# A one-core hybrid encoder layer: three pairs of split weight buffers and four raw ones, in place of four and three

## Chip, cores and metric

The kernel runs on one core of one Trainium2 chip. The metric is the device time of one launch in microseconds; lower is better. The engines are named as in the profile: PE is TensorE, PEld its weight load, DVE VectorE, ACT ScalarE, POOL GpSimd, SP the engine whose queue issues the DMAs.

## What is computed

One layer of a streaming encoder over 320 tokens (256 prompt, 64 sample), model width 2048, all in float32. The parts of the reference that matter:

```python
x = x + 0.5 * _swiglu(_rmsnorm(x, ffn1_norm), w_gate, w_up, w_down)      # d_ff 5632
z = _rmsnorm(x, mix_norm) @ w_in                                           # S5 input, MLA latents, memory query, gates
y_ssm: S5 scan, gelu, then  y_ssm * sigmoid(y_ssm @ ssm_w_glu + b)
y_mla: 16 heads, scores -> softmax -> values, keys and values from a 512-wide latent
y_mem: 4 heads over 256 memory tokens
merged = g_ssm * (y_ssm @ w_br_ssm) + g_mla * (y_mla @ w_br_mla) + g_mem * (y_mem @ w_br_mem)
x = x + merged @ w_out
x = x + 0.5 * _swiglu(_rmsnorm(x, ffn2_norm), w_gate, w_up, w_down)
```

Nearly all of the work is products of 320 token columns with float32 weights that are read from memory once.

## The kernel before

The token columns stay in SBUF, features on the partitions. The weights stream through in 848 numbered chunks of mostly 256 rows by 512 columns (128x1024 on chip, 512 KB). The numbering fixes the order for every engine: 0 to 15 memory keys and values, 16 to 279 FFN 1 (`CH_FFN1`), 280 to 335 the input projection (`CH_Z`), 336 to 383 four attention passes of 12 chunks (`CH_MLA`: the memory pass and three MLA passes, which also attend with the heads before them), 384 to 391 the GLU of the S5 branch (`CH_GLU`, with the last four MLA heads beside it), 392 to 583 gates, branches and output projection (`CH_MERGE`), 584 to 847 FFN 2 (`CH_FFN2`).

Each float32 product is made of three products in the PE's rounded format. For a chunk c four engines do one step each, and each engine goes through its own instruction stream strictly in order:

- SP, `load` (L401): the DMA into `raw[c % RAW]`, once POOL has split chunk c - RAW (`w_lo`).
- ACT, `round_w` (L408): `whi`, the rounded part, a copy of `raw` into buffer c % SPL, once the DMA has landed and PE has finished chunk c - SPL (`w_used`).
- POOL, `split_w` (L416): `wlo`, the rest, raw minus `whi`, in one instruction or in four.
- PE, `in_groups` (L426): 24 matmuls for a full chunk, 8 each with `whi` and the activations' high part (L462, L486, L500), `whi` and their low part (L463, L487, L501), and `wlo` (L464, L488, L502), which waits for `w_lo`.

ACT and DVE also do everything else, between their steps for the weights. On ACT, in the order of the code, these stand between roundings:

- at the start, the scaling of the memory tokens (`scale_h("mem")`, L777): one pair of tiles ahead of each of the first eight roundings; DVE then splits them (L1469), squares and sums them, and writes `mkT` (L1548), which frees the PSUM banks for FFN 1;
- in the input projection, `drain(w)` (L912): the copy of a finished window out of PSUM, after the rounding of its successor's third chunk; PE's next window waits for it. After the last chunks' roundings the square root for the kv norm (L793, `root("kv")`), then the loads of the past keys and the first memory softmax;
- in each attention pass of 12 chunks (`mla_rounds`), the softmaxes of heads 0 to 3 (L943) ahead of the roundings of chunks 4, 6, 9 and 11. PE computes the scores (L1273) of a head ahead of its own chunks 0, 2, 5 and 7 and waits there for the softmax of the head before (`exp_ready`), turns the probabilities (L1289) and multiplies them with the values (L1298);
- in the GLU, the lines shown below. PE's scores stand ahead of its chunks 384, 385, 386 and 387; ahead of chunk 388 it waits for the first two sigmoids of the first window;

```python
                for c in range(8):
                    if c in (4, 5, 6, 7):
                        softmax(MLA_ATT, mla_p[(c - 4) % 2], AT_MLA + 12 + c - 4)
                    if c == 7:
                        e.wait_ge(lat_out, 32)
                        glu_gate(0)
                    round_w(e, CH_GLU + c, 2 * WIN)
                    if c >= 4:
                        scale_h("mix2", x, G_MIX, 2 * c - 8, 2 * c - 6)
                for c in range(3):
                    round_w(e, CH_MERGE + c, 2 * WIN)
                glu_gate(1)
```

- at the head of the merge DVE makes the branch operands (`u`, `yshi`, `yslo`, `yahi`, `yalo`, L1490 and L2016 to L2022) from tiles of 128x2560 and 128x5120.

Of the kernel before, what the change touches and what calls it, by code (L numbers as in the profile page):

```python
# [48 lines left out]
BLKS = B_P + 1 + B_S  # L49
OP_QP, OP_TZ, OP_EE, OP_DEC = 2 * S_IT * 128, 4 * S_IT * 128, 5 * S_IT * 128, 5 * S_IT * 128 + 2 * S_IT * BLKS  # L50
OP_COLS = OP_DEC + S_IT * BLKS
RAW, SPL = 3, 4


G_FFN1, G_MIX, G_FFN2, G_FIN, G_MEM, G_Q, G_KV, G_BGLU, G_D = 0, 16, 32, 48, 64, 80, 86, 90, 98
# [2109 lines left out]
```

## Time and profile before

| | us |
|---|---|
| median of three runs | 3107.88 |
| lowest and highest | 3106.55, 3111.03 |
| the profiled execution | 3110.03 |
| its span in the trace | 3108.2 |
| PE busy | 3046.3 (98%) |
| PEld busy | 3013.5 (97%) |
| DVE busy | 1125.3 (36%) |
| ACT busy | 1089.4 (35%) |
| POOL busy | 2128.6 (68%) |
| DMA | 471.90 MB, mean 152 GB/s |

The granted TensorE clock is 0.995 of full speed on average over the span. Matmuls are pipelined and their ends modelled: a matmul of 320 columns is listed with some 0.31 us, but the next one starts 0.15 us after it, which is how the chain of waits shows them. The span is 1.8 us shorter than the execution's time.

### The profile page before, as it was taken

Reading aid. Unit: us, or ns where it says so; the run is one execution under the profiler, and the core shown is the slowest. Engines: PE = TensorE matmul, PEld = TensorE weight load, DVE = VectorE, ACT = ScalarE, POOL = GpSimd, SP = SyncE. Lnnn points to the kernel's source line nnn. Section 1 sums busy time; section 2 is a strip of 40 time slices with the busy share of each in tenths; the row PEclk is TensorE's granted clock in tenths of the full one; section 3 lists DMA queues with packets and bytes.
Section 4 is the critical chain, followed back from the end, with each engine's and each line's share of the span. In section 5 each row is a group of like instructions: output and inputs, shape, how many; then the busy total and the mean of one; then the engine's idle time right before and its main releaser. Section 6 shows DMA issues by size and latency. Waiting matters only on the chain.

```text
span 3108.2 us, 52169 instructions
## 1 busy us (share of the span) xinstructions
PE 3046.3 (98%) x20534; PEld 3013.5 (97%) x20534; DVE 1125.3 (36%) x2022; ACT 1089.4 (35%) x1400; POOL 2128.6 (68%) x1385
## 2 busy tenths in 40 slices
PE   7999999999999999999999999999999999999997
PEld 6999999999999999899999999999999999999997
DVE  7645344344422567755702121115122222122214
ACT  5433334333333433333433333334333333333332
POOL 9876666666666767654776666766766666666664
PEclk9999999999999999999999999999999999999998
DMA  6555555555555554333355455554554555555543
GB/s 209 175 155 167 168 154 170 169 171 172 168 168 159 173 206 134 98 93 96 112 159 150 145 154 150 150 149 142 157 149 149 149 149 148 150 150 150 150 149 108
DMA packets 243459, 471.90 MB, mean 152 GB/s; under 512 B 14800, under 2 KB 35856, under 8 KB 241296
## 3 DMA queue, kind: packets, MB, share of 16 engines
q1 hardware_dynamic: 241040, 455.81, 48.5%
q10 hardware_dynamic: 2304, 14.47, 1.3%
q8 instruction: 83, 1.36, 0.2%
q14 instruction: 32, 0.26, 0.0%
HBM read 451.28 MB, written 18.94 MB: 151 GB/s over the span
## 4 chain that ended last, share of the span: by engine, by line
PE 91%; DVE 5%; POOL 2%; DMA 1%; issue 1%; ACT 1%; SPq 0%; DVEq 0%; ACTq 0%; POOLq 0%
PE banks L464 27%; PE banks L462 27%; PE banks L463 27%; POOL wlo L422 2%; PE banks L486 1%; PE banks L488 1%; PE banks L487 1%; PE banks L1273 1%; PE banks L1298 1%; DMA raw<-i_w_in 1%; DVE elh L1490 1%; DVE hlo L1469 0%; PE banks L500 0%; PE banks L501 0%; PE banks L502 0%
## 5 line engine op out<-in xcount | busy, mean ns | idle before, releaser
L422 POOL TENSOR_TENSOR wlo<-raw,whi 128x1024 fp32r<-128x1024 f32 (+6 forms) x1352 | 2100.6, 1573 | 942.8 <-ACT whi L414 941.8
L414 ACT ACTIVATE whi<-raw 128x1024 fp32r<-128x1024 f32 (+4 forms) x848 | 868.1, 1027 | 1830.2 <-PE banks L464 1447.0
L462 PE MATMUL banks<-hhi,whi 128*128 128x320 f32 (+1 forms) x4008 | 1188.2, 310 | 19.7 <-DVE hlo L1469 11.1
L463 PE MATMUL banks<-hlo,whi 128*128 128x320 f32 (+1 forms) x4008 | 1184.4, 309 | 0.0
L462 PEld LDWEIGHTS banks<-hhi,whi 128*128 128x128 f32 x4008 | 755.3, 188 | 21.8 <-issue 12.8
L463 PEld LDWEIGHTS banks<-hlo,whi 128*128 128x128 f32 x4008 | 755.2, 188 | 0.5 <-issue 0.2
L464 PE MATMUL banks<-hhi,wlo 128*128 128x320 f32 (+1 forms) x4008 | 682.5, 309 | 5.6 <-POOL wlo L422 5.6
L464 PEld LDWEIGHTS banks<-hhi,wlo 128*128 128x128 f32 x4008 | 610.7, 188 | 8.1 <-POOL wlo L422 7.9
L462 PE MATMUL banks<-phi,whi 128*128 128x320 f32 x1408 | 416.5, 309 | 2.0 <-DVE silu_g L1703 2.0
L463 PE MATMUL banks<-plo,whi 128*128 128x320 f32 x1408 | 416.4, 309 | 0.0
L1680 DVE SCALAR_TENSOR_TENSOR x<-banks,x 128x320 f32<-128x320 f32 x416 | 175.2, 484 | 521.8 <-PE banks L464 521.8
L462 PEld LDWEIGHTS banks<-phi,whi 128*128 128x128 f32 x1408 | 264.3, 188 | 2.2 <-issue 2.2
L463 PEld LDWEIGHTS banks<-plo,whi 128*128 128x128 f32 x1408 | 264.2, 188 | 0.0
L464 PE MATMUL banks<-phi,wlo 128*128 128x320 f32 x1408 | 242.2, 309 | 0.0
L464 PEld LDWEIGHTS banks<-phi,wlo 128*128 128x128 f32 x1408 | 215.5, 188 | 0.0
L1720 DVE TENSOR_TENSOR banks<-banks,silu_g 128x320 f32<-128x320 f32 x88 | 43.3, 492 | 398.8 <-PE banks L464 398.8
L1703 DVE TENSOR_TENSOR silu_g<-banks,rstd 128x320 f32<-128x320 f32 x88 | 37.1, 484 | 350.9 <-PE banks L464 349.7
L2029 DVE TENSOR_TENSOR gate<-banks,rstd_mix 128x320 f32<-128x320 f32 x48 | 20.2, 483 | 273.8 <-PE banks L464 273.8
L462 PE MATMUL banks<-mhi,whi 128*128 128x320 f32 x256 | 75.9, 310 | 0.1
L463 PE MATMUL banks<-yalo,whi 128*128 128x320 f32 x256 | 75.8, 309 | 0.0
L462 PE MATMUL banks<-yahi,whi 128*128 128x320 f32 x256 | 75.8, 309 | 0.0
L463 PE MATMUL banks<-mlo,whi 128*128 128x320 f32 x256 | 75.7, 309 | 0.0
(290 smaller groups left out, 2645.2 us busy)
## 6 DMA issues: line engine op xcount, KB each, us to landing
raw<-i_ffn_w_gate SPq DMA_DIRECT2D x176, 512.0 KB, 3.7
raw<-i_ffn_w_up SPq DMA_DIRECT2D x176, 512.0 KB, 3.7
raw<-i_ffn_w_down SPq DMA_DIRECT2D x176, 512.0 KB, 3.9
raw<-i_w_in SPq DMA_DIRECT2D x136, 512.0 KB, 3.7
raw<-i_w_post SPq DMA_DIRECT2D x80, 512.0 KB, 4.0
s_operators<-op ACTq DMA_DIRECT2D x8, 1254.0 KB, 5.6
op<-s_operators SPq DMA_DIRECT2D x8, 1254.0 KB, 6.0
raw<-i_w_uq SPq DMA_DIRECT2D x16, 384.0 KB, 3.2
```

Of the source, the lines that this page charges most:

```text
L414: e.activation(whi[:, c % SPL, 0:size], raw[:, slot, 0:size], ACT.Copy).then_inc(w_hi, 1)
L422: ins = e.tensor_tensor(wlo[:, c % SPL, s], raw[:, c % RAW, s], whi[:, c % SPL, s].bitcast(F32), ALU.subtract)
L462: e.matmul(out, wh[:, q, s], ahi[:, k + q, 0:cols], start=first and q == 0, stop=False)
L463: return e.matmul(out, wh[:, q, s], alo[:, k + q, 0:cols], start=False, stop=False)
L464: ins = e.matmul(out, wl[:, q, s], ahi[:, k + q, 0:cols], start=False, stop=last and q == n - 1)
L486: e.matmul(out, wh[:, q, s], ahi[:, k + q, 0:cols], start=first and q == 0, stop=False)
L487: return e.matmul(out, wh[:, q, s], alo[:, k + q, 0:cols], start=False, stop=False)
L488: ins = e.matmul(out, wl[:, q, s], ahi[:, k + q, 0:cols], start=False, stop=last and q == n - 1)
L1273: ins = e.matmul(banks[:, bank, col:col + nk], a, b, start=n_ == 0, stop=n_ == len(ops) - 1)
L1680: ins = e.scalar_tensor_tensor(out=x[:, 4 * w + m], in0=banks[:, 4 * half + m, 0:N], scalar=scale, in1=x[:, 4 * w + m], op0=ALU.mult, op1= ...
L1703: ins = e.tensor_tensor(silu_g[:, m], banks[:, m, 0:N], rstd[:], ALU.mult)
L1720: e.tensor_tensor(o, o, silu_g[:, m], ALU.mult).then_inc(prod_set, 1)
```

## The change

Only the two buffer counts change; the number of raw-buffer semaphores, the buffer indices c % RAW and c % SPL, and the waits of `load` and `round_w` follow from them, in the straight code and in the loops.

```diff
@@ -49,7 +49,7 @@
-RAW, SPL = 3, 4
+RAW, SPL = 4, 3
```

One raw buffer takes 4 KB per partition and one pair of split buffers 8 KB, so all that lies behind them in SBUF moves down by 4 KB.

## Rows read from the trace of the kernel before

**Rows 1.** Page, part 1: busy time, share of the span and instructions of each engine.
```profile
PE 3046.3 (98%) x20534; PEld 3013.5 (97%) x20534; DVE 1125.3 (36%) x2022; ACT 1089.4 (35%) x1400; POOL 2128.6 (68%) x1385
```

**Rows 2.** Waits, whole span: engine line waited for: us in total, times, longest.
```profile
ACT whi L414 <- PE banks L464: 1447.0, 612, 6.9
```

**Rows 3.** Timeline of ACT, FFN 1: start, us, instruction [idle before <- releaser].
```profile
348.29 1.06 ACT L414 ACTIVATE whi<-raw 128x1024 fp32r<-128x1024 f32 x1 [2.46 <-PE banks L464]
```

**Rows 4.** Chain of waits (start, us, what), POOL timeline, windows row; first 95 us.
```profile
22.24 3.64 DMA raw<-i_w_mem_k
...
26.87 0.90 ACT hhi L777 x2
...
68.29 1.15 DVE mkT L1548
...
94.74 1.17 PE banks L464 x8
...
89.94 1.32 POOL L422 TENSOR_TENSOR wlo<-raw,whi 128x256 fp32r<-128x256 f32 x1
...
30.00:75.00 45.00, 36.06 (x182) 30.28 (x181) 43.87 (x52) 21.68 (x32) 45.00 (x51) 0.96 0.67 210
```

**Rows 5.** Timeline of ACT, input projection.
```profile
1203.16 1.06 ACT L414 ACTIVATE whi<-raw 128x1024 fp32r<-128x1024 f32 x1 [3.18 <-PE banks L464]
1208.23 1.24 ACT L912 ACTIVATE ckvT<-banks 128x1280 f32<-128x1280 f32 x1 [4.01 <-PE banks L464]
```

**Rows 6.** Timeline of ACT, end of the input projection.
```profile
1241.69 0.53 ACT L414 ACTIVATE whi<-raw 128x384 fp32r<-128x384 f32 x1 [6.89 <-PE banks L464]
1245.27 0.47 ACT L793 ACTIVATE rstd_kv<-mean 128x320 f32<-128x320 f32 x1 [3.05 <-DVE mean L1450]
```

**Rows 7.** Chain of waits and timeline of ACT, first MLA pass.
```profile
1326.21 0.55 PE banks L1289 x5
...
1328.08 1.96 PE banks L1273 x12
...
1324.97 0.37 ACT L943 ACTIVATE mla_p<-banks,stats 128x128 f32<-128x128 f32 x1 [2.26 <-DVE stats L1810]
...
1326.42 1.06 ACT L414 ACTIVATE whi<-raw 128x1024 fp32r<-128x1024 f32 x1
```

**Rows 8.** Timeline of ACT, GLU.
```profile
1468.64 1.06 ACT L414 ACTIVATE whi<-raw 128x1024 fp32r<-128x1024 f32 x1 [0.73 <-PE banks L488]
1469.60 1.90 ACT L777 ACTIVATE hhi<-x,gains 128x320 fp32r<-128x320 f32 x4
...
1486.03 0.37 ACT L943 ACTIVATE mla_p<-banks,stats 128x128 f32<-128x128 f32 x1 [1.37 <-DVE stats L1810]
...
...
1488.78 1.78 ACT L987 ACTIVATE sgl<-banks,gains 128x320 f32<-128x320 f32 x4
```

**Rows 9.** Chain of waits, GLU: PE's scores (L1273) and value products (L1298).
```profile
1468.54 1.96 PE banks L1273 x12
...
1475.61 2.02 PE banks L1273 x12
...
1488.83 1.05 PE banks L1298 x8
```

**Rows 10.** Chain of waits and one windows row, head of the merge.
```profile
1511.84 30.28 POOL wlo L422 x6
...
1536.00:1544.00 8.00, 6.94 (x47) 6.68 (x46) 5.46 (x5) 2.22 (x2) 8.00 (x2) 1.00 0.27 69
```

**Rows 11.** Windows: stretch, us, busy of PE, PEld, DVE, ACT, POOL, PEclk, DMA, GB/s.
```profile
1230.60:1235.20 4.60, 0.30 (x3) 0.04 (x1) 4.54 (x6) 1.18 (x2) 4.60 (x5) 0.97 0.51 130
1235.30:1238.30 3.00, 3.00 (x7) 2.21 (x8) 3.00 (x2) 0.00 (x0) 3.00 (x3) 0.50 0.00 0
248.00:250.30 2.30, 0.35 (x3) 0.09 (x2) 2.16 (x7) 1.88 (x9) 0.00 (x0) 1.00 0.00 0
250.30:254.00 3.70, 3.70 (x25) 3.70 (x26) 1.46 (x4) 3.67 (x7) 1.15 (x1) 1.00 0.00 0
```

## What the change should do, predicted before it ran

> **What bounds the kernel now.** I read the page first: PE is busy in 98% of the span [rows 1]. Then the totals of waits: ACT's roundings wait 1447 us for PE, 612 times [rows 2]. The feed stands idle until PE gives a buffer back, so PE paces nearly everything. One chunk of an FFN shows it: the rounding takes 1.06 us after 2.46 us of idle time that PE ends, 3.52 us in all [rows 3]. That is PE's time for the 24 matmuls of a chunk, and no number of buffers changes it. What can change is where PE waits, so I then followed the chain of waits through the places where it leaves PE: the start, the input projection's end, the attention passes, the GLU and the head of the merge.
>
> **What the change does to the feed.** With SPL buffer pairs, ACT may round chunk c when PE has finished chunk c-SPL: now c-4, then c-3. With RAW raw buffers, SP may load chunk c when POOL has split c-RAW: now c-3, then c-4. RAW + SPL stays 7, so in steady state SP issues each load at the same moment as now; the lead moves from split to raw chunks. In the FFNs the rounding moves 3.52 us later, from a lead of three chunks less the rounding (10.56 - 0.26 - 1.06, about 9.2 us) to 5.7 us: nothing waits, price 0. The cover is that lead, and it is gone where ACT has over 5.7 us of other work between two roundings; in the FFN bodies' rows ACT's idle time before each rounding is like that of [rows 3]. No instruction is added or removed. DMA transfers keep their sizes.
>
> The risk lies in ACT's queue, which is in order. A rounding that waits for PE holds back everything behind it. Where ACT's next step is one that PE itself waits for, the later rounding puts ACT's whole step behind PE's last chunk. I take such places in order.
>
> **1. Start: a gain.** ACT scales mem tiles between roundings; the rounding of chunk 6 waits for its load, which is issued at 22.24 us and takes 3.64 us, so the last scaling starts only at 26.87 us, and the DVE chain behind it (a row of squares and S5 constants) runs without a break to the mkT write, which ends at 69.44 us (68.29 + 1.15) and lets PE start the FFN [rows 4]. With four raw buffers this load goes out one split earlier (about 3.2 us), and the rounding is then held by PE's chunk 3 at about 23.4 us: 2.5 us earlier. The PE stall of 3.7 us before the FFN shrinks by as much, and the clock may then not fall (1.6 us, see 6). But POOL has no idle time at all between 30 and 75 us, and at chunk 22 its split ends at 91.26 (89.94 + 1.32) while PE takes it up at 94.74 [rows 4], and POOL itself doesn't come sooner. With the 0.16 us that the chain view sets a matmul late, PE's margin there is 3.3 us. So the gain is at most 3.3 us; I take -3.3, bounds 0 and -4.1 (2.5 + 1.6, were POOL no limit).
>
> **2. End of the input projection: +1.7 us.** ACT copies a finished window out of PSUM (at 1208.23) and PE waits for that before the next window. Now the rounding ahead of it is long done, at 1203.16 [rows 5]. With three pairs it waits for the same last chunk as the copy does and then goes first with its 1.06 us: +1.0. Chunk 338's rounding, now at 1241.69 and 3.6 us ahead of the square root at 1245.27 [rows 6], moves 3.5 us to the end of chunk 335 and then stands right ahead of it: between 0 and the 0.5 us that it takes, 0.4 taken. The rounding of 339 ahead of the first softmax: 0.3. Bounds 1.0 and 3.
>
> **3. MLA passes: +2.0 us.** In each of three passes, head 3's scores on PE wait for head 2's softmax on ACT. After PE's chunk 353 come a turn at 1326.21 and a short chunk; the scores start at 1328.08, 1.87 us later [rows 7]. With three pairs the rounding of 356 waits for 353's end: 0.1 for the signal, 0.96 from the rounding's start to the next one's (as in step 4), and a softmax of 1.45 (1324.97 to 1326.42 [rows 7]) make 2.51. That is 0.65 late, three times. Bounds 0 and 4.
>
> **4. GLU: +14.8 us.** Here the same happens four times in a row. The turn of a rounding on ACT is 0.96 us (1468.64 to 1469.60 [rows 8]). (a) Softmax 0 stands behind the rounding of chunk 387, which waits for 383 now and for 384 after the change. PE starts scores 1 at 1468.54, right at 384's end [rows 9]; then it waits 0.1 + 0.96 + 1.45 = 2.5 us. (b) Softmax 1 stands behind the rounding of 388 and four scalings of hhi (1.90 us; their turn on ACT is 1.87). From 385's end ACT needs 0.1 + 0.96 + 1.87 + 1.45 = 4.4 us, while PE has one product of 1.05 us: +3.3. (c) The same for scores 2 to 3: +3.3. (d) Before chunk 388 PE waits for the first two sigmoids, which ACT does after softmax 3: from softmax 3's start it is 2.75 us to the sigmoids (1486.03 to 1488.78 [rows 8], a table load among it), and two of the four take half of 1.78, 0.9. From 387's end: 0.1 + 0.96 + 1.87 + 2.75 + 0.9 = 6.6 us against 1.05 of PE work (1488.83 on [rows 9]): +5.6. Sum 14.8 (2.5 + 3.3 + 3.3 + 5.6, rounded up). The price of (d) holds because nothing else on PE can go first. Bounds: 10 if the scalings run in less, 18 if a split on POOL slows DVE's normalising.
>
> **5. Second sigmoids and the head of the merge: +3.5 us.** The rounding of 394 goes behind chunk 391, and four sigmoids (1.78 us [rows 8]) follow it; PE's gate window waits. Now the first two are done beforehand: +1.9. Then DVE works on 128x2560 and 128x5120 tiles beside the splits: six splits take 30.28 us, 5 us each, and PE, which lives on its lead, is idle for 1.06 us where the sixth ends, at 1542.12 [rows 10]. With one pair less, POOL enters that stretch one split behind: the sixth in line is chunk 400, not 401. PE wants it 3.52 us sooner, is itself 1.9 us later by then, and so waits 1.06 + 3.52 - 1.9 = 2.7 us: +1.6. Bounds 0 and 5. The Trainium skill (SBUF — State Buffer, on the shared port pair of VectorE and GpSimd) says that the pair is locked for a whole instruction and not shared. By that rule the turn-taking is exact and the sum is +1.6; if the two shared bandwidth the splits would only be slow in proportion, and it would be about +3.
>
> **6. Clock: +5.1 us.** After 4.6 us in which PE was busy for 0.30, the granted clock was 0.50, that is 1.2 GHz, over the next 3 us; after 2.3 us with 0.35 busy it stayed at 1.00, 2.4 GHz [rows 11]. Three us at half speed lose 1.5 us of work; with the edges I take 1.7 each. Stalls (b), (c) and (d) are 3.3 to 5.6 us: three times 1.7. (a) and the merge stall lie between the two rows; bounds 0 and 8.5.
>
> The other places cost near nothing: the merge's gate sigmoids wait for DVE anyway; the S5 section is paced by its operator loads; at FFN2's head chunk 587 has a lead of 2 us and loses it: +0.3.
>
> **Sum.** -3.3 + 1.7 + 2.0 + 14.8 + 3.5 + 5.1 + 0.3 = +24.1 us on the profiled execution (3110.0 us, span 3108.2). The median shown, 3107.9, is 2.1 us less; I keep the difference and predict 3132.
>
> **Rivals.** (A) The waits don't add up: ACT's step behind a rounding is hidden by a reserve I misread, as when PE's beside-work is really ready to run in another order. For it: PE's trace shows almost no idle time in the GLU now. Against: that is just what a schedule with no reserve looks like, with scores 1 starting at 384's end. It leaves steps 1, 2 and part of 3: 3107.9 + 1 = 3109, within 0.2%. 4%. The Trainium skill's general advice (Trainium Kernel Development and Optimization, Best Practices) is to double-buffer, and says no more than that; by it three pairs are as good as four and this rival is the answer. No row here settles it beforehand.
> (B) The other side: the start's gain (-3.3) is real and, in addition, each place where a rounding waits for DMA (the S5 section, the first chunks of a phase) gains from the fourth raw buffer, up to 3.4 us in the input projection, while ACT's blocks cost under 2 us. It wins from the point where step 4 is under 5 us; it gives 3107.9 - 7 = 3101. Against it: in the S5 section SP's loads stand behind the operator loads, which wait for PE's S5 steps and not for a raw buffer. 4%.
> (C) Only the direct waits cost, the clock holds and (d) is partly covered: 3107.9 - 3.3 + 1.7 + 2 + 9 = 3117. 13%.
> (D) The stretch beside DVE breaks its turn-taking and loses another split or two, and the clock falls five times or more: 3107.9 + 24 + 5 + 9 = 3146. 9%.
> My forecast: 70%, 3125 to 3141 by its own bounds. The range 3115 to 3145 takes in (C) and most of (D).
>
> A measurement of this kernel can tell about 0.2% (6 us) from no change. Faster 0.04 (B); same 0.05 (A and a sliver of C); slower 0.91.
>
> **What would show it.** The chain of waits between 1462 and 1525 us should name ACT (softmax, sgl) three or four times, with PE idle ahead of scores in the GLU by 2.5, 3.3, 3.3 and 5.6 us; ACT's roundings in the FFN should start 3.5 us later against PE with no PE stall; the FFN should start some 3 us sooner; the second granted-clock falls should stand behind the stalls in the GLU. If PE shows no stall there, step 4 is wrong and with it the forecast.

## The result

The changed kernel takes 3143.9 us (median of four runs, 3142.0 to 3146.9), the kernel before 3107.3 us (median of four, 3106.6 to 3111.0). The ratio is 1.0114, with a 95% interval of 1.0101 to 1.0126: 36.6 us slower. The profiled executions are 3142.02 and 3110.03 us, with spans of 3140.0 and 3108.2 us, so the traces account for 31.8 us; the rest lies in which executions were profiled, one below its median and one above. All places below are read from these two traces.

First the totals of the profile after, to be laid beside [rows 1] and [rows 2] (page, part 1; then one row of the totals of waits: us in total, times, longest).

```profile
PE 3058.2 (97%) x20534; PEld 3024.1 (96%) x20534; DVE 1122.5 (36%) x2022; ACT 1093.0 (35%) x1400; POOL 2130.0 (68%) x1385
```

```profile
ACT whi L414 <- PE banks L464: 1746.3, 727, 6.5
```

ACT now waits 1746 us for PE, 300 us more than in [rows 2], and nearly all of that costs nothing. DVE, ACT and POOL run the same numbers of instructions, and their busy times differ by at most 3.6 us. PE's busy time has grown by 12 us for the same 20534 matmuls: part of the loss is not waiting, but matmuls that ran slower. The mean granted clock over the span is 0.990 against 0.995. That counts half clock while PE stands idle too, which costs nothing. Up to the end of chunk 847 the trace after has 34.7 us in which PE is busy at half clock, the trace before 13.3 us. Half of each, 17.4 and 6.7 us, is lost; the difference, 10.7 us, is a third of the 31.8.

Where the time went, by PE's arrival at the first matmul of a chunk in both timelines (after minus before, us):

| chunk | before | after | difference | what lies between |
|---|---|---|---|---|
| 17, FFN 1 | 74.64 | 70.60 | -4.04 | start |
| 67 | 253.92 | 254.20 | +0.28 | first FFN block |
| 280, input projection | 1024.96 | 1025.24 | +0.28 | FFN 1 |
| 285 | 1049.05 | 1046.89 | -2.16 | head of the projection |
| 336, attention | 1250.93 | 1249.43 | -1.50 | rest of the projection |
| 384, GLU | 1464.72 | 1466.91 | +2.19 | attention passes |
| 391, last of the GLU | 1502.08 | 1526.51 | +24.43 | four late steps of ACT |
| 393, merge | 1510.43 | 1538.25 | +27.82 | second sigmoids |
| 402 | 1543.43 | 1574.10 | +30.67 | splits beside DVE's large tiles |
| 588, FFN 2 | 2170.49 | 2202.30 | +31.81 | head of FFN 2 |
| 847, last | 3083.25 | 3115.06 | +31.81 | FFN 2 |

**FFNs.** The steady state is as forecast. ACT's rounding in FFN 1 (timeline of ACT) is the row of [rows 3] to the hundredth, still held by PE alone, only with one chunk less between it and its use.

```profile
345.06 1.06 ACT L414 ACTIVATE whi<-raw 128x1024 fp32r<-128x1024 f32 x1 [2.46 <-PE banks L464]
```

**GLU.** The chain of waits (start, us, what), to be laid beside [rows 9]. PE's last matmuls of chunk 384, 385 and 387 (L488) are each followed by ACT's rounding and then by the step that PE waits for:

```profile
1470.15 0.60 PE banks L488 x4
1470.83 1.06 ACT whi L414
1471.91 0.91 ACT mla_p L943 x4
1472.84 0.52 ACT mla_p L943 x2
1473.39 2.23 PE banks L1273 x12
...
1478.51 1.19 PE banks L488 x8
1479.78 1.06 ACT whi L414
1480.84 1.81 ACT hhi L777 x4
1482.67 0.91 ACT mla_p L943 x4
1483.60 0.52 ACT mla_p L943 x2
1484.16 2.88 PE banks L1273 x12
...
1505.17 0.60 PE banks L488 x4
1505.86 1.06 ACT whi L414
...
1510.20 1.28 ACT L987
1511.49 0.95 ACT sgl L987 x2
1512.49 0.63 PE banks L486
```

Scores 1 start at 1473.39, 2.6 us after chunk 384 has ended (1470.15 + 0.60). Scores 2 start at 1484.16: chunk 385 ends at 1479.70, a value product of 1.05 us follows [rows 9], so PE stands for 3.4 us. Scores 3 repeat that, 3.4 us (PE idle from 1493.1 to 1496.54). Chunk 388 starts at 1512.49, after 387's end at 1505.77 and again a product: 5.7 us. The forecast had 2.5, 3.3, 3.3 and 5.6.

**Clock.** What PE did in each idle stretch and behind it (windows: stretch, us, busy of PE, PEld, DVE, ACT, POOL, PEclk, DMA, GB/s), as in [rows 11]:

```profile
244.40:248.20 3.80, 0.20 (x2) 0.00 (x0) 3.63 (x11) 1.80 (x8) 0.00 (x0) 0.78 0.01 3
248.30:252.30 4.00, 3.99 (x15) 4.00 (x16) 1.47 (x4) 3.96 (x7) 1.45 (x1) 0.50 0.00 0
1205.50:1208.00 2.50, 0.24 (x2) 0.00 (x0) 0.00 (x0) 2.16 (x2) 1.03 (x2) 1.00 0.64 210
1209.10:1212.50 3.40, 3.40 (x15) 3.40 (x15) 2.67 (x6) 0.69 (x2) 0.66 (x1) 0.50 0.48 139
1470.80:1473.40 2.60, 0.01 (x1) 0.01 (x1) 0.03 (x1) 2.48 (x7) 1.44 (x3) 1.00 0.51 186
1473.40:1476.80 3.40, 3.40 (x23) 3.28 (x24) 2.86 (x8) 0.00 (x0) 1.33 (x2) 1.00 0.26 60
1480.50:1484.10 3.60, 0.23 (x3) 0.09 (x1) 0.00 (x0) 3.56 (x11) 2.77 (x4) 1.00 0.00 0
1485.60:1489.00 3.40, 3.40 (x15) 3.31 (x14) 2.00 (x7) 0.00 (x0) 0.00 (x0) 0.50 0.26 99
1496.00:1502.00 6.00, 5.46 (x19) 5.01 (x20) 2.69 (x9) 0.49 (x2) 0.08 (x1) 0.50 0.28 87
```

At full speed PE starts some 24 matmuls in 3.5 us; in three of the windows at 0.50, 3.4 to 4.0 us long, it starts 15. The length of one stall does not settle what follows. A stall of 2.5 us at 1205 had half clock behind it, one of 2.6 us at 1470 had not, and the same goes for one place in two kernels: the stall of some 2 us in [rows 11] left the clock at 1.00, and in a later run, whose code is the same up to there, it did not (window of the kernel before with only yahi and yalo made later, the last but one run below; PE idle for 1.94 us, 1.95 in the trace before):

```profile
248.80:252.20 3.40, 3.40 (x14) 3.40 (x14) 1.25 (x4) 3.36 (x7) 1.07 (x1) 0.50 0.00 0
```

Behind one stall the half clock lasted up to 6.8 us (1495.8 to 1502.6).

**Attention pass.** ACT's timeline in the first MLA pass: rounding, then softmax, as the forecast had turned round the order of [rows 7]. PE's chunk 353 ends at 1326.15, the scores start at 1328.75 in the chain of waits: 2.6 us, against 1.87 in [rows 7].

```profile
1326.18 1.06 ACT L414 ACTIVATE whi<-raw 128x1024 fp32r<-128x1024 f32 x1 [4.07 <-PE banks L488]
1327.26 0.37 ACT L943 ACTIVATE mla_p<-banks,stats 128x128 f32<-128x128 f32 x1
```

**Merge head.** Chain of waits and timeline of PE, to be laid beside [rows 10]. There are five slow splits here, of chunks 395 to 399, where the kernel before has six, of 396 to 401; PE waits for the last of them in both, so here in chunk 399:

```profile
1539.65 24.70 POOL wlo L422 x5
```

```profile
1564.39 2.50 PE L464 MATMUL banks<-hhi,wlo 128*128 128x320 f32 x8 [2.51 <-POOL wlo L422]
```

**Start and first block.** The start went as forecast: in the chain of waits the last scaling begins at 24.59 us (26.87 in [rows 4]) and mkT is written from 65.79 us (68.29 in [rows 4]), 2.5 us earlier; the stretch at half clock that the trace of before has at 71.0 us did not come, 1.5 us more. By chunk 67 the two traces are level again; the first run below shows that this is not the start's gain being given back.

```profile
24.59 0.81 ACT hhi L777 x2
...
65.79 1.15 DVE mkT L1548
```

### The profile page after: what moved, and what is told of

Read it like the earlier page. It is cut to its first block, busy times and chain, and to the rows that moved or that the text cites. A ratio compares the mean times of both kernels' runs of the same rounds, so it can differ in the third digit from the quotient of the medians.

```text
span 3140.0 us, 52111 instructions
## 1 busy us (share of the span) xinstructions
PE 3058.2 (97%) x20534; PEld 3024.1 (96%) x20534; DVE 1122.5 (36%) x2022; ACT 1093.0 (35%) x1400; POOL 2130.0 (68%) x1385
## 4 chain that ended last, share of the span: by engine, by line
PE 91%; DVE 5%; ACT 1%; POOL 1%; issue 1%; DMA 0%; SPq 0%; DVEq 0%; ACTq 0%
PE banks L464 27%; PE banks L462 27%; PE banks L463 27%; PE banks L1273 1%; PE banks L486 1%; PE banks L487 1%; PE banks L488 1%; POOL wlo L422 1%; DVE hlo L1469 1%; PE banks L1298 1%; DVE elh L1490 1%; DVE u L1856 0%; PE banks L500 0%; ACT whi L414 0%; PE banks L501 0%
## 5 line engine op out<-in xcount | busy, mean ns | idle before, releaser
L462 PEld LDWEIGHTS banks<-hhi,whi 128*128 128x128 f32 x4008 | 755.4, 188 | 22.4 <-issue 14.8
```

Of the source, the lines that this page charges most:

```text
L462: e.matmul(out, wh[:, q, s], ahi[:, k + q, 0:cols], start=first and q == 0, stop=False)
```

## The experiments

The theory: a rounding that waits for the chunk that PE finished last holds back ACT's whole queue, and where ACT's next step is one that PE waits for, PE stands idle; each such stall then costs a stretch at half clock on top. The rivals: the feed itself (loads, splits) is late; the fourth raw buffer disturbs; half clock costs nothing.

**One pair less, and no raw buffer more.**

```diff
-RAW, SPL = 3, 4
+RAW, SPL = 3, 3
```

> Three raw buffers and three split pairs: the loss of the fourth pair alone. Theory (the split pair carries the whole loss; the fourth raw buffer buys 4 us at the start, which the first FFN block gives back around 248 us because VectorE, not TensorE, sets the time there): the four stalls of the GLU stay at 3.0, 3.7, 3.7 and 6.0 us, the start gain is gone, and the time is 3144 to 3150 us. Rival 1 (the order of loads that four raw buffers bring is what disturbs): no stalls in the GLU and about 3108. Rival 2 (the fourth raw buffer is worth its 4 us to the end): 3148 or more with the first FFN chunks 4 us later and no catching up at 248.

Measured: 3151.9 us, ratio to before 1.0137 (1.0120 to 1.0154). PE's idle stretches in the GLU are the same ones (2.66, 3.43, 3.43 and 5.69 us), so the missing pair alone makes the loss there, and rival 1 falls. But the time is 2 us above the theory's range and inside rival 2's: with three pairs the fourth raw buffer is worth 8.0 us (3151.9 - 3143.9), twice what I had given it, or 6.2 us if each kernel is set against the kernel before that was run beside it (42.8 and 36.6 us).

The first FFN block is where the theory fails. It had the block give the start's gain back because DVE sets the time there. This run starts FFN 1 only 1.1 us before the kernel before, where the changed kernel starts 4.0 us before it, and yet PE is idle for the same 3.72 us in front of chunk 66. DVE's chain of small S5 instructions meets the same split of POOL in it (timeline of DVE, this run):

```profile
241.88 2.08 DVE L1628 TENSOR_TENSOR pq<-sw,s5v 128x128 f32<-128x128 f32 x1 [0.43 <-DVE elh L1490]
```

All seven kernels with three pairs in this study have this slow instruction and an idle stretch of 3.72 or 3.73 us; all five with four pairs have neither, and 1.94 or 1.95 us, also the one that starts FFN 1 1.7 us early. So the 1.8 us here are a price of the missing pair. The start's gain of the fourth raw buffer over this run, 2.95 us at chunk 17, is 1.75 us at chunk 67; the 1.2 us between are in the main half clock behind the same stall, 6.8 us in the changed kernel and 3.4 us here. Rival 2, that the fourth raw buffer's gain at the start lasts, is the one that holds.

The larger place is the head of the input projection. Chain of waits of this run, and ACT's wait for the same load in the changed kernel (timeline):

```profile
1014.89 13.41 DMA raw<-i_w_in
```

```profile
1021.80 1.06 ACT L414 ACTIVATE whi<-raw 128x1024 fp32r<-128x1024 f32 x1 [2.73 <-DMA raw<-i_w_in]
```

With three of each the load of chunk 280 is on the way when ACT has long been idle (its rounding waits 7.5 us for it there, 2.7 us in the changed kernel), and PE waits 2.4 us for chunk 280. From chunk 280's start to chunk 285's, PE takes 25.3 us in this run and 21.65 us in the changed kernel. The 24.1 us of the kernel before (1024.96 to 1049.05) are no measure of three raw buffers: four later runs with three raw buffers, four pairs and the same code up to there take 21.7 to 22.3 us. It fits that this place feels the sum of the two counts, seven or six, and not the fourth raw buffer as such. Of the 10.9 us between this run's trace and the changed kernel's, 7.9 have been lost by chunk 285; 2.6 of the rest lie in the GLU, where this run has one more stretch at half clock (1482.8 to 1486.2 us). The counterpart, four of each, was not tried.

**ACT's order mended in the GLU.** The pairs stay three; only what stands first in ACT's queue changes.

```diff
                 for c in range(8):
-                    if c in (4, 5, 6, 7):
-                        softmax(MLA_ATT, mla_p[(c - 4) % 2], AT_MLA + 12 + c - 4)
-                    if c == 7:
+                    if c in (3, 4, 5, 6):
+                        softmax(MLA_ATT, mla_p[(c - 3) % 2], AT_MLA + 12 + c - 3)
+                    if c == 6:
                         e.wait_ge(lat_out, 32)
                         glu_gate(0)
...
-                for c in range(3):
+                for c in range(2):
                     round_w(e, CH_MERGE + c, 2 * WIN)
                 glu_gate(1)
+                round_w(e, CH_MERGE + 2, 2 * WIN)
```

> The changed kernel with ScalarE's order mended in the GLU alone: each softmax stands one rounding earlier (ahead of the roundings of chunks 387 to 390 instead of 388 to 391), the first sigmoids with the last of them, and the second sigmoids ahead of the rounding of chunk 394. Theory (a rounding that waits for the last chunk holds the softmax behind it): the stalls of 3.0, 3.7, 3.7, 6.0 and 3.2 us go to under 1 us each, with them the half clock there (17 + 3.4 us of it, 10 us lost), in all 24 to 26 us: 3118 to 3121. Rival (the feed itself, split or load, is late in the GLU, or VectorE is): the stalls stay and the time is within 5 us of 3144.

Measured: 3119.7 us, 24.2 us less than the changed kernel, inside the expectation. The chain of waits shows scores 1 right behind chunk 384, as in [rows 9], and ACT's timeline why: ACT was done with the softmax and idle for 0.7 us before the rounding could start.

```profile
1469.20 0.59 PE banks L488 x4
1469.79 1.96 PE banks L1274 x12
```

```profile
1467.73 0.37 ACT L943 ACTIVATE mla_p<-banks,stats 128x128 f32<-128x128 f32 x1 [2.26 <-DVE stats L1811]
...
1469.89 1.06 ACT L414 ACTIVATE whi<-raw 128x1024 fp32r<-128x1024 f32 x1 [0.73 <-PE banks L488]
```

From chunk 384 to 392 this kernel is 24.1 us quicker than the changed one. Since neither loads nor splits were touched, the feed was not late in the GLU.

**The same in the attention passes and the input projection**, on top of the mended GLU.

```diff
-                    if n % 8 == 3 and w >= 2:
+                    if n % 8 == 2 and w >= 2:
                         drain(w)
...
-                        if j in (4, 6, 9, 11):
-                            h = (4, 6, 9, 11).index(j)
+                        if j in (3, 5, 8, 10):
+                            h = (3, 5, 8, 10).index(j)
                             softmax(att, p_sb[h % 2], base + h, i)
```

> As the run with the GLU mended, and the same move in the attention passes (each softmax one rounding earlier) and in the input projection (the copy out of PSUM one rounding earlier). Theory: the stalls of 1.05 us ahead of the fourth scores in three passes (0.7 each), the 1.0 us at 1205 and the clock falls at 1209 and 1274 go: 3111 to 3116. Rival (those places wait for VectorE, and the late rounding was hidden): the same as with the GLU alone, 3118 to 3121.

Measured: 3116.7 us, 1.0024 (1.0015 to 1.0034) of before; 0.7 us above the theory's range, 1.3 below the rival's. At chunk 392 this kernel is 1.0 us ahead of the kernel before. So the whole loss in attention and GLU was ACT's order. It then falls back by 5.1 us up to its arrival at chunk 401, 4.4 of them in chunk 400, where PE waits for a split, and by 1.1 us at the head of FFN 2. The mended order doesn't touch these places.

**TensorE kept busy in its stalls.** All waits of the changed kernel stay; PE does work of no use in them.

```diff
+                def busy(n):
+                    for _ in range(n):
+                        e.matmul(banks[:, 6, 0:N], gyhi[:, 0, 0:P], gyhi[:, 0], start=True, stop=True)
...
                     if part == "S":
+                        if i is None and h > 0:
+                            busy((0, 16, 20, 20)[h])
...
+                    if c == 4:
+                        busy(32)
                     if c % 4 == 0:
                         e.wait_ge(half_free[0], done - 1)
...
                 e.wait_ge(pv_out, AT_MLA + 16)
+                busy(16)
```

> The changed kernel, its stalls unchanged, but TensorE fills them: 16, 20 and 20 idle matmuls of 320 columns ahead of scores 1, 2 and 3, 32 ahead of chunk 388 and 16 ahead of the merge, written to a bank that nobody reads. They are 104 matmuls, 15 us of work, more than the computation needs. Theory (each stall costs itself and then a stretch at half clock): the scores still start as late after the chunk before them, but the clock stays at full speed from 1465 to 1540 us, where 20 us at half speed cost 10 us; the time falls by 8 to 10 us to 3134 to 3136. Rival (the half clock is no matter of idle time, or it costs nothing since TensorE waits anyway): 3144, or up to 3150 where the added matmuls delay the scores.

Measured: 3134.2 us, inside the theory's range and 9.7 us less than the changed kernel, with 104 matmuls more. Windows of this run, then of the changed kernel for the same stretches (columns as above):

```profile
1480.00:1492.00 12.00, 11.55 (x81) 11.11 (x80) 3.45 (x11) 5.52 (x14) 3.35 (x5) 1.00 0.15 44
1492.00:1504.00 12.00, 11.55 (x79) 11.11 (x78) 3.44 (x11) 5.52 (x14) 4.07 (x7) 1.00 0.16 45
1504.00:1516.00 12.00, 11.05 (x76) 10.73 (x75) 5.37 (x11) 7.65 (x18) 4.33 (x6) 1.00 0.15 46
```

```profile
1480.00:1492.00 12.00, 8.57 (x49) 8.24 (x48) 3.44 (x11) 4.07 (x11) 2.77 (x4) 0.86 0.14 44
1492.00:1504.00 12.00, 8.57 (x40) 7.93 (x39) 3.44 (x11) 4.29 (x11) 2.77 (x4) 0.72 0.14 44
1504.00:1516.00 12.00, 6.32 (x34) 6.13 (x33) 1.53 (x5) 7.34 (x16) 2.77 (x4) 0.73 0.14 46
```

The chain still runs through rounding, scaling and softmax (1479.59, 1480.65 and 1482.48 us), and the scores start at 1483.97 us as late behind chunk 385 as before. Only the clock differs, 1.00 throughout. From chunk 384 to chunk 402 the loss against the kernel before falls from 28.5 to 19.6 us, so some 9 us of it are the price of the clock and not of the waits. The Trainium skill (TensorE: Matmul & The Clock Gate, HAM oscillation) speaks of idle gaps that send the clock down; the traces agree that gaps do it, though not every one did, and this run adds that work without use in them prevented it here.

**Is the mended order simply better?** All of it, with the numbers of buffers of the kernel before.

```diff
-RAW, SPL = 4, 3
+RAW, SPL = 3, 4
```

> The kernel before (three raw buffers, four pairs) with the same mended order on ScalarE as the run with all of it (GLU, attention passes, input projection). Theory (with four pairs no rounding ever held a softmax, so the old order had cost nothing there): within 3 us of the kernel before, at the most 1 us faster through the copies out of PSUM. Rival (the new order is simply a better order, and the mended runs were comparing against a weak kernel): 5 us or more below the kernel before.

Measured: 3113.7 us, 1.0011 (1.0002 to 1.0020): 3.4 us slower than before, a little more than the theory's 3 us, which the interval (0.6 to 6.2 us) does not rule out; the rival falls. Up to chunk 392 it is 1.8 us ahead. Then PE waits for splits and falls back by 1.4 us in chunk 398 and by 5.1 us in 399 (3.8 us of waiting, then half clock). DVE had finished mix2's splits sooner and came to its large tiles at 1506.31 us (timeline of DVE), not at 1510.9, and the chain of waits then shows POOL, as [rows 10] does:

```profile
1506.31 2.81 DVE L1491 TENSOR_TENSOR u<-gyhi,gylo 128x2560 f32<-128x2560 f32 x1
```

```profile
1505.97 31.43 POOL wlo L422 x6
```

The six slow splits begin 5.9 us earlier than in [rows 10], and the sixth, still some 31 us later, is now of chunk 399. DVE, being free sooner, had moved the collision to an earlier chunk. That the old order costs nothing with four pairs holds; that the new one is harmless there does not.

**Smaller pieces on DVE, and a later rounding at FFN 2's head**, on top of all of the mended order.

```diff
-                e.tensor_copy(yahi[:], ymla[:]).then_inc(ya_split, 1)
+                for g in range(4):
+                    ins = e.tensor_copy(yahi[:, 4 * g:4 * g + 4], ymla[:, 4 * g:4 * g + 4])
+                ins.then_inc(ya_split, 1)
```

```diff
-                        if w < 3:
-                            round_w(e, c0 + w, 2 * WIN)
+                        for r in ({1: (0,), 2: (1, 2)} if name == "ffn2" else {0: (0,), 1: (1,), 2: (2,)}).get(w, ()):
+                            round_w(e, c0 + r, 2 * WIN)
```

yalo is cut in the same way.

> The changed kernel with all of the mended order and two edits more. First, VectorE makes yahi and yalo in four pieces each of 128x1280, in place of one instruction each of 128x5120; second, at the head of the second FFN the roundings stand one scaling later. Theory (at the merge head GpSimd gets one turn per VectorE instruction, so that longer instructions mean later splits; at the FFN head the roundings hold the squares, and these hold VectorE): against the run with all the order mended, the stall of 4.1 us and its half clock at 1537 to 1545 us go (4.4 us at chunks 400 and 401) and 1.1 us at chunk 587, in sum 3111 to 3112. Rival for the merge (GpSimd and VectorE share the port by bandwidth, and the sizes of instructions don't matter): only the 1.1 us, 3115 to 3116.

Measured: 3119.6 us, 2.9 us more than without the two edits (1.8 us if each is set against its own kernel before), where 5 us less were expected. At the merge head the mechanism was right and the sum wrong: the stall at chunks 400 and 401 is gone (5.6 us regained), for POOL gets a turn per piece. But each turn delays DVE: yahi takes 11.79 us where it had taken 4.92, the gate's product comes at 1548.39 us (1538.77 without pieces), ACT's sigmoid waits for it, and behind that stands the rounding of chunk 403, which PE wants. Timeline of DVE, then of ACT, in this run:

```profile
1528.85 11.79 DVE L2022 CAST yahi<-ymla 128x1280 fp32r<-128x1280 f32 x4
...
1548.39 1.67 DVE L2035 TENSOR_TENSOR gate<-banks,rstd_mix 128x320 f32<-128x320 f32 x4
```

```profile
1550.09 1.27 ACT L1017 ACTIVATE gate<-gate 128x1280 f32<-128x1280 f32 x1 [12.16 <-DVE gate L2035]
1551.27 2.94 ACT L414 ACTIVATE whi<-raw 128x1024 fp32r<-128x1024 f32 x3
```

That costs 7.3 us at chunks 403 and 404: ACT's queue in order again. At FFN 2's head the theory itself failed: the later roundings lost 1.6 us instead of gaining 1.1, and how to mend that place is left open. The pieces alone were also put into the kernel before with the mended order.

> The kernel before with the mended order and yahi and yalo in four pieces each. Theory (the stall of 1.4 us at 1541 us is of the same kind): it goes, 1 to 1.5 us below the run of the kernel before with the mended order. Rival (VectorE itself is late with more turns, and the merge's first branch waits for it): 0 to 3 us slower.

Measured: 3114.3 us, ratio 1.0011 (1.0002 to 1.0020), the same as without the pieces, where the theory had 1 to 1.5 us less: 6.8 us regained at chunks 399 to 401, 7.3 lost at 403 and 404. The expectation spoke of a stall of 1.4 us; with the mended order it is the larger one just shown.

**The two large instructions later, whole.** Only their place changes; they are needed at the third branch.

```diff
-                e.tensor_copy(yahi[:], ymla[:]).then_inc(ya_split, 1)
-                e.wait_ge(ya_split, 1)
-                e.tensor_tensor(yalo[:], ymla[:], yahi[:].bitcast(F32), ALU.subtract).then_inc(ya_split, 1)
...
                         ins.then_inc(half_free[1], 1)
                         wait(e, half_free[1], g[1] + before + 1, i, 5)
+                        if b == 0 and step == "head":
+                            e.tensor_copy(yahi[:], ymla[:]).then_inc(ya_split, 1)
+                            e.wait_ge(ya_split, 1)
+                            e.tensor_tensor(yalo[:], ymla[:], yahi[:].bitcast(F32), ALU.subtract).then_inc(ya_split, 1)
```

> The changed kernel with all of the mended order on ScalarE, and yahi and yalo, whole as they were, made after the first branch's merging (behind chunk 403) instead of straight behind yslo. Theory (the sizes don't matter by themselves; POOL falls behind by one turn per VectorE instruction, and six of these in a row are more than three pairs can cover, four are not): no stall at chunks 399 to 403, and the rounding of 403 is not held, since VectorE comes to the gate in time: 4.4 us less than the run with all the order mended, 3112 to 3113. Rival (the two large instructions stall the splits in their new place just as much): 3115 to 3118 with a stall near 1560 us.

Measured: 3109.6 us, ratio to before 0.9999 (0.9990 to 1.0008), 7.2 us less than without the move; 6.3 us of it from chunk 392 to 402 in the traces, where 4.4 in all and 3112 to 3113 us were expected. With three pairs and four raw buffers, and order and place mended, no difference from the kernel before can be told. The move alone, with three pairs and the old order of ACT, was not run. The timeline of DVE shows the second pair of instructions far behind the first, and POOL (its timeline, last row) makes six splits in 19.84 us beside them, with PE held up by 0.1 us:

```profile
1521.64 4.91 DVE L2018 TENSOR_TENSOR yslo<-u,yshi 128x2560 fp32r<-128x2560 f32 x1
...
1550.83 4.12 DVE L2041 CAST yahi<-ymla 128x5120 fp32r<-128x5120 f32 x1
1554.98 7.58 DVE L2043 TENSOR_TENSOR yalo<-ymla,yahi 128x5120 fp32r<-128x5120 f32 x1
```

```profile
1553.38 19.84 POOL L422 TENSOR_TENSOR wlo<-raw,whi 128x1024 fp32r<-128x1024 f32 x6 [1.11 <-ACT whi L414]
```

The same move in the kernel before, alone and then with the mended order of attention passes and projection:

> The kernel before with that one move of yahi and yalo, nothing else. Theory: its stall of 1.4 us at 1541 us goes: 1 to 1.5 us faster than the kernel before. Rival: VectorE comes too late with yahi and yalo for the third branch or for the first merging: 0 to 5 us slower.

> The kernel before with that move and with the mended order in the attention passes and the input projection, but with the old order in the GLU and behind it (there the new one cost 4.4 us at the merge head of the kernel before, as VectorE came to its large tiles 4.6 us sooner). Theory: the 1.8 us that the mended order had gained by chunk 392, and 1.0 to 1.5 from the move: 2 to 3 us faster than the kernel before. Rival (the 1.8 us were a matter of the profiled execution): as the run with the move alone.

Measured: 3108.3 us, 0.9995 (0.9986 to 1.0004), which the runs can't tell from no change, though the trace lacks the stall at 1541 us and is 1.3 us quicker from chunk 392 to 402; and 3106.2 us, 0.9988 (0.9979 to 0.9997), 3.0 us below the kernel before. Expected were 1 to 1.5 us and 2 to 3 us less; 0.9 and 3.0 were measured, the first not clear of noise. The last one is the fastest kernel of this study.

## Why the prediction was right, and where it was not

3132 us was forecast, in a range of 3115 to 3145; 3143.9 us were measured, in the range's upper end. Of the 11.9 us between them 7.7 are the sum's error in the two traces (24.1 forecast, 31.8 measured); the rest lies in which executions were profiled. By the steps (all in the two traces, forecast then measured):

1. **Start**: -3.3 and -4.0. Right in place and nearly in size: 2.5 us from the load that goes out sooner, 1.5 from the half clock that didn't come. The bound that I had set it, POOL's split of chunk 22 standing still at 91.26 us, was wrong: this split ended at 90.66 us, and PE lost 0.3 us to POOL there. What failed is a term put at nothing: the forecast had none between 95 us and the input projection. In the first FFN block PE waits for a chain of DVE's small S5 instructions, and where a split on POOL stands in its way, such an instruction takes 2 us and more. With three pairs every split comes one chunk later against this chain, so that eight splits meet it and not seven (timelines of DVE: first before, then after, the same instruction):

```profile
242.97 0.29 DVE L1628 TENSOR_TENSOR pq<-sw,s5v 128x128 f32<-128x128 f32 x1 [0.43 <-DVE elh L1490]
```

```profile
239.21 2.08 DVE L1628 TENSOR_TENSOR pq<-sw,s5v 128x128 f32<-128x128 f32 x1 [0.43 <-DVE elh L1490]
```

   That is 1.8 us; PE's stall there grew from 2.3 to 4 us, and half clock behind it cost some 2.3 us. With the 0.3 us at chunk 22 this makes +4.3 up to chunk 67, unforecast. That the two traces are level at 254.20 us is chance: a gain of the fourth raw buffer and a price of the missing pair, of like size.
2. **Input projection**: +1.7 and -1.8 (from +0.28 to -1.50). The copy out of PSUM came late by the 1.0 us forecast (PE takes 6.25 us from chunk 327 to 328, 5.25 before), with 1.5 us of half clock behind it. Of these 2.5 us only 1.0 are left at chunk 336, since PE waits for DVE's qmT there in both traces. The minus comes from the head of the projection, 2.4 us, and it is luck: the profiled execution of before was slow there, with half clock from 1043.8 us on, and four other runs of the same code take 1.8 to 2.4 us less than it. It is no gain of the fourth raw buffer, which rival B had for this place.
3. **Attention passes**: +2.0 and +3.7. The waits were right, 0.7, 0.8 and 0.8 us for a forecast of 0.65 each; half clock behind an earlier stall, from 1274 us on, added 1.4.
4. **GLU**: +14.8 and 15.1 for the four stalls (2.6, 3.4, 3.4, 5.7). The step with the most weight in the sum held, in mechanism and in size. The mended order removed it.
5. **Second sigmoids and merge head**: +1.9 and 1.8 for the sigmoids; +1.6 and 1.5 for the split (PE waits 2.51 us where it had been idle for 1.06 [rows 10]). Half clock behind both, 1.5 us at chunk 393 and the rest at 399 and 400, brings it to +6.2 in all from chunk 391 to 402. The size of the split's term came out right by luck. I had the sixth split in line, of chunk 400, as the one that PE waits for. It is the fifth, of chunk 399, two chunks ahead of before's: DVE's first large tile (1535.30 us) meets no split, since ACT's late rounding of chunk 395 leaves POOL idle until 1539.65 us, and DVE comes to its last one 5.6 us sooner against PE than in the kernel before. The Trainium skill's rule (SBUF — State Buffer, on the shared port pair) fits: the pair is locked for whole instructions. The trace shows one split per DVE instruction, and the pieces showed both sides of that.
6. **Clock**: +5.1, and this is the term that was mis-sized. I had counted three of the GLU's stalls. From the GLU's 22.2 us (2.19 to 24.43) 15.1 are stalls and 7.1 are clock; two stretches more lie in the merge and three elsewhere (246, 1209 and 1274 us), against two of before's that did not come (71 and 1044 us). Net of before it comes to 10.7 us, by PE's busy time at half clock. The rate was right, 1.5 to 3 us per fall; the count was wrong, since stalls of 2.5 us, which I had placed in between, were followed by half clock twice in three times, and since PE could stay at half clock for 6.8 us behind one stall.
7. **FFN 2's head**: +0.3 and +1.1. The split of chunk 587 had a lead of 2.05 us, and I assumed that it would hardly move against PE. It moved by 3.05 us. By the timelines the roundings of 584 and 585 hold back squares, and DVE's sums behind them; the run that moved these roundings lost more, so that the cause is argued and not shown.

The two unforecast terms, +4.3 in the first block and the 2.4 us the other way at the projection's head, partly cancel; the sum missed by the clock. Rival D had named this (five falls or more) with 9%, for 3146 us; it came closest, in the clock, though not in another lost split. Rival A, that a reserve hides it all, fell with the first stall. The Trainium skill's plain advice to double-buffer (Trainium Kernel Development and Optimization, Best Practices) is not refuted but too coarse: three pairs with four raw buffers cost 36.6 us here or nothing that can be told, depending on the order of ACT's queue and the place of two instructions in DVE's.

## What to carry to other kernels

A buffer count is also a distance between queues: with one less, work done ahead on an in-order engine waits for the newest product instead of the one before, and drags along everything queued behind it. So before a count is reduced, list what stands behind each such wait, and move the steps that the bottleneck engine needs ahead of it. A stall on TensorE is to be priced with the half clock that may follow it. And before a gain of 2 us at one place is put down to the change, look at the same place in other runs of the same code: the 2.4 us at the projection's head and part of the first block's 4.3 us were chance.

## What the runs showed of the hardware

- A third of the loss (10.7 of 31.8 us) was clock, not waiting, and 9.7 us of the whole came back for 104 matmuls without use.
- Whether the clock falls behind the same stall differs from run to run. Behind the same wait of 4.0 us at 244 us the clock was at one half for 6.8 us in the changed kernel and for 3.4 us in the one with the GLU mended. Behind the wait of 1.95 us at 248 us it stayed up in the trace before and fell in the four other kernels with four pairs. The half clock at 71.0 us in the profiled execution of before did not come in the kernel before with only the later yahi and yalo, which is the same up to there. Some 1.5 us in a sum of this kind are thus chance.
- POOL's splits and DVE's instructions took turns, one each: six splits took 30.28 us in the kernel before, 30.19 us with all the order mended and 31.43 us in the kernel before with that order, whatever chunks they belonged to. In the kernel before DVE's six large instructions end at 1513.75, 1518.70, 1522.33, 1527.28, 1532.24 and 1539.87 us, and each slow split ends 2.2 to 2.3 us behind one of them.
